# Summing the prompt's expert values by token instead of by slot in a PEER layer

## The chip, the cores and the metric

One core of one Trainium2 chip runs one decoder layer. The metric is the device time of one execution in microseconds (us); a row of times gives the median of several runs. A profile is taken of one execution, and all rows below come from it.

## What is computed

The layer is a hybrid mixer (a state-space part, windowed attention, attention to memory tokens) and then a PEER feed-forward layer, for 512 prompt tokens and 32 sample tokens of width 1024. Only the PEER part matters here. Cut from the reference:

```
q = (xc @ wq).reshape(c, PEER_HEADS, 2, PEER_HALF)          # 8 heads, two halves of 128
s1, s2 = q[:, :, 0] @ k1.T, q[:, :, 1] @ k2.T               # 128 keys each
v1, i1 = top_k(s1, 16); v2, i2 = top_k(s2, 16)
sc, ci = top_k(all 256 sums v1 + v2, 16)
expert = i1[ci // 16] * 128 + i2[ci % 16]                   # a number below 16384
gate = softmax(sc)
a = einsum('chkd,cd->chk', u_tab[expert], xc)
wgt = gate * gelu(a)
y = einsum('chk,chkd->cd', wgt, v_tab[expert])
```

Each token so has 128 slots (8 heads of 16 experts). For each slot a row of 1024 floats (4 KB) comes from the table `peer_u`, and another from `peer_v`. Both tables lie in HBM.

## The kernel before

The program runs in stages: input projection, state-space part, attention, gate, and then `experts` (the PEER part), which takes most of the time. `experts` works on five tiles in the order sample, prompt 0, 1, 2, 3: k is 0 for the sample tile and 1 to 4 for the prompt tiles of 128 tokens. The 32 sample tokens are spread so that their tile has 32 slots on 128 partitions; a prompt tile has 128 slots. `steps` lists all (tile, slot) pairs: `NS` is 32 + 4 x 128 = 544 steps, and `first` = [0, 32, 160, 288, 416, 544] says where each tile begins.

A step n stands for one slot of one tile, and in it:

- POOL (GpSimd) starts an indirect DMA that gathers 128 rows of `peer_u`, one to each partition (token), into a ring U of `RU` = 7 buffers (L1180). It waits until the dot product seven steps earlier has freed the buffer.
- DVE multiplies those rows by the normed tokens and sums each row (L1346, "the dot").
- Every 16 steps ACT applies GELU (L1417) and DVE multiplies by the gate (`weights`, L1310).
- `LAG` = 34 steps later POOL gathers the 128 rows of `peer_v` for the same slot into a ring V of `RV` = 8 buffers (L1189); it waits until the sum eight values earlier is done.
- ACT writes the slot's weights on the diagonal of a 128x128 tile (L1422, ring of 4), and TensorE (PE) multiplies this diagonal by the gathered rows, adding into one 128x1024 accumulator in PSUM (L1540): two matmuls of 128x128 weights and 512 columns, each of which the profile shows as two passes.

POOL has one instruction stream, and U and V gathers alternate in it: if one waits, all behind it wait.

The expert numbers come from routing. Every prompt tile is routed in four parts (b = 0 to 3, two heads each): PE forms queries (L1465), turns them (L1475) and scores them (L1503), ACT copies them between, and DVE runs `route` (top-k and numbers, from L1222 to L1285), in one piece between two dots. Where each part stands is set by hand, in steps: `query` gives the step of a part's queries, and `QTURN`, `SCORE`, `ROUTE`, `GATES` and others how many steps behind it each further piece comes. In this version the four parts of a tile are 8 steps apart. When a tile's sums are complete, `result` adds them to the residual (L1316), and SP stores the tile.

## Time and profile before

| | us |
|---|---|
| median of 3 runs | 1925.48 (1922.91 to 1929.19) |
| span of the profiled execution, first to last instruction | 1932.6 |
| POOL busy | 1271.4 (66%) |
| PE busy | 1477.8 (76%) |
| DVE busy | 1073.3 (56%) |
| ACT busy | 372.7 (19%) |
| software DMA queue | 571.18 MB in 156928 packets, 77.3% of the 16 engines |

The page gives no time of the profiled execution apart from its span; the span stands 7.1 us over the median of the runs (0.37%), so a time in the trace is scaled to a run by taking 7 us off. The first gather is issued at 380.92 us, so `experts` takes the last 1550 us. The busy shares are means over stages: in the long stretches between two routings PE is busy for about 75% of the time, and POOL for 76%.

### The profile page before, as it was taken

How to read it: one execution, taken by the hardware profiler on the slowest of the kernel's cores; microseconds unless marked ns; L12 is line 12 of the kernel's file. 1: busy time of each engine (PE TensorE's matmuls, PEld its weight loads, DVE VectorE, ACT ScalarE, POOL GpSimd, SP SyncE). 2: the span in 40 equal slices, each digit the busy share in tenths (PEclk: the TensorE clock that was granted, in tenths of full speed). 3: DMA queues.
4: the chain of work that ended last, by engine and by line, in shares of the span. 5: the costliest groups of instructions: out<-in, count | busy, mean ns of one | idle time of the engine just before them, and what ended most of it. 6: DMA issues, size and time to landing. Idle time of an engine off the chain costs nothing.

```text
span 1932.6 us, 14654 instructions
## 1 busy us (share of the span) xinstructions
PE 1477.8 (76%) x4385; PEld 627.3 (32%) x4385; DVE 1073.3 (56%) x2669; ACT 372.7 (19%) x891; POOL 1271.4 (66%) x1303
## 2 busy tenths in 40 slices
PE   7096478697959977777997776789867777777789
PEld 3055256242314422222442222234322222222233
DVE  4932441486785884445499444447964444444430
ACT  1023223102212211111221111112211111111111
POOL 2902820067777677777777777777777777777773
PEclk9598668899989989999998999999999999999999
DMA  7004407179999899999999999999999999999996
GB/s 304 16 24 89 139 26 319 39 247 321 342 351 381 301 346 402 410 408 409 410 336 346 361 374 372 404 410 362 347 353 374 388 410 408 409 409 409 409 402 231
DMA packets 171053, 618.32 MB, mean 320 GB/s; under 512 B 19728, under 2 KB 25184, under 8 KB 169984
## 3 DMA queue, kind: packets, MB, share of 16 engines
q0 software_dynamic: 156928, 571.18, 77.3%
q1 hardware_dynamic: 14048, 46.22, 7.0%
q8 instruction: 36, 0.59, 0.1%
q14 instruction: 41, 0.34, 0.0%
HBM read 610.52 MB, written 5.19 MB: 319 GB/s over the span
## 4 chain that ended last, share of the span: by engine, by line
PE 24%; DMA 19%; POOL 16%; DVE 15%; issue 7%; ACT 1%; DVEq 0%; ACTq 0%
PE sb_peer_acc L1540 19%; DMA sb_kept_V<-peer_v,sb_kept_expert 17%; POOL sb_peer_U L1180 9%; POOL sb_kept_V L1189 7%; DVE sb_peer_U L1346 4%; PE sb_peer_pq L1465 4%; DMA sb_peer_U<-peer_u,sb_kept_expert 1%; DVE sb_peer_hot L1281 1%; DVE sb_peer_f L1284 1%; DVE sb_peer_idx L1233 1%; DVE sb_peer_idx L1225 1%; DVE sb_peer_left L1226 1%; DVE sb_peer_val L1230 1%; DMA sb_peer_U<-peer_u,sb_peer_es 1%; DVE sb_peer_hot L1283 1%
## 5 line engine op out<-in xcount | busy, mean ns | idle before, releaser
L1540 PE MATMUL sb_peer_acc<-sb_kept_V,sb_peer_dg 128*128 128x512 f32 (+1 forms) x2176 | 1051.9, 619 | 311.7 <-DMA sb_kept_V<-peer_v,sb_kept_expert 205.1
L1346 DVE CUSTOM_DVE_ANT_0 sb_peer_U<-sb_peer_U,sb_rows_xn 128x1024 f32<-128x1024 f32 x512 | 619.6, 1223 | 546.4 <-DMA sb_peer_U<-peer_u,sb_kept_expert 536.7
L1540 PEld LDWEIGHTS sb_peer_acc<-sb_kept_V,sb_peer_dg 128*128 128x128 f32 (+1 forms) x2176 | 380.9, 189 | 958.5 <-issue 504.2
L1189 POOL DMA_INDIRECT sb_kept_V<-peer_v,sb_kept_expert x512 | 550.2, 1075 | 168.8 <-issue 93.5
L1180 POOL DMA_INDIRECT sb_peer_U<-peer_u,sb_kept_expert x512 | 522.2, 1020 | 185.0 <-issue 151.1
L1422 ACT ACTIVATE sb_peer_dg<-sb_kept_ident,sb_peer_wt 128x128 f32<-128x128 f32 (+1 forms) x544 | 210.6, 395 | 1069.8 <-PE sb_peer_acc L1540 841.4
L1180 POOL DMA_INDIRECT sb_peer_U<-peer_u,sb_peer_es x32 | 43.0, 1344 | 142.5 <-DVE sb_peer_es L1285 122.2
L1465 PE MATMUL sb_peer_pq<-sb_rows_wq,sb_peer_xnT 128*128 128x512 f32 x256 | 114.2, 599 | 1.1 <-ACT sb_peer_xnT L1374 1.1
L459 PE MATMUL sb_proj_pz<-sb_proj_w_in,sb_proj_xT 128*128 128x512 f32 (+1 forms) x192 | 73.4, 544 | 8.1 <-DVE sb_proj_xT L317 8.1
L1465 PEld LDWEIGHTS sb_peer_pq<-sb_rows_wq,sb_peer_xnT 128*128 128x128 f32 x256 | 49.0, 192 | 63.8 <-issue 62.3
L459 PEld LDWEIGHTS sb_proj_pz<-sb_proj_w_in,sb_proj_xT 128*128 128x128 f32 x192 | 37.9, 200 | 42.7 <-issue 41.1
L622 POOL MEMSET sb_rows_wq<- 16x4096 f32 x1 | 3.5, 3504 | 68.2 <-POOLq L163 68.2
L436 PE MATMUL sb_proj_pt<-sb_kept_ident,sb_proj_zn 128*128 128x128 f32 (+1 forms) x29 | 4.8, 296 | 55.8 <-DVE sb_proj_zn L425 52.6
L1346 DVE DVE_READ_ACCUMULATOR2_ANT sb_peer_a<- 128x1 f32 x544 | 44.4, 82 | 0.0
L1346 DVE CUSTOM_DVE_ANT_0 sb_peer_U<-sb_peer_U,sb_peer_xs 128x1024 f32<-128x1024 f32 x32 | 38.2, 1222 | 7.1 <-DMA sb_peer_U<-peer_u,sb_peer_es 7.0
L1189 POOL DMA_INDIRECT sb_kept_V<-peer_v,sb_peer_es x32 | 35.7, 1116 | 9.7 <-issue 9.1
L691 PE MATMUL sb_blend_pp<-sb_kept_ident,sb_rows_wq 128*128 128x128 f32 x60 | 12.8, 381 | 37.6 <-DVE sb_rows_wq L853 37.6
L632 POOL TENSOR_TENSOR sb_blend_prod<-sb_tables_A,sb_tables_W 128x64 f32<-128x64 f32 x64 | 25.4, 397 | 18.9 <-ACT sb_y_wg L941 14.0
L225 POOL TENSOR_TENSOR sb_tables_W<-sb_tables_Lrev,sb_tables_bb 128x2048 f32<-128x2048 f32 x2 | 7.7, 3872 | 37.2 <-DVE sb_tables_A L389 37.1
L1369 ACT ACTIVATE sb_peer_rowq<-sb_peer_pq 128x512 f32<-128x512 f32 x17 | 10.1, 593 | 105.3 <-PE sb_peer_pq L1465 95.5
L1035 DVE TENSOR_TENSOR sb_rows_xn<-sb_gate_yT,sb_gate_sg 128x64 f32<-128x64 f32 x32 | 5.4, 270 | 43.2 <-ACT sb_gate_sg L1022 43.2
L393 DVE TENSOR_SCALAR sb_proj_memT<-sb_proj_memT,sb_proj_g 128x256 f32<-128x256 f32 x8 | 29.4, 3740 | 0.0
(259 smaller groups left out, 1079.3 us busy)
## 6 DMA issues: line engine op xcount, KB each, us to landing
sb_peer_U<-peer_u,sb_kept_expert POOLq DMA_INDIRECT x512, 6.6
sb_kept_V<-peer_v,sb_kept_expert POOLq DMA_INDIRECT x512, 6.6
sb_proj_w_in<-w_in SPq DMA_DIRECT2D x8, 640.0 KB, 10.7
sb_kept_V<-w_out SPq DMA_DIRECT2D x1, 4096.0 KB, 13.3
sb_proj_xT<-xT SPq DMA_DIRECT2D x8, 272.0 KB, 9.6
sb_proj_x<-x_tok SPq DMA_DIRECT2D x4, 512.0 KB, 12.4
sb_proj_w_mem<-w_mem SPq DMA_DIRECT2D x1, 2048.0 KB, 19.7
sb_blend_MT<-sb_rows_wq SPq DMA_DIRECT2D x8, 256.0 KB, 10.0
```

What stands on the lines that cost most here:

```text
L393: dve.tensor_scalar(memT[:, k, :], memT[:, k, :], g1[:, 1, k:k + 1], None, ALU.mult).then_inc(s_gain, 1)
L459: mm = pe.matmul(pz[j % 2][:r, c:c + w], xT[:, k, j * P:j * P + r], w_in[:, k, c:c + w], start=(k == 0), stop=(k == KD - 1))
L632: pool.tensor_tensor(prod[:, :, :, :], A8[:, :, :, :], widen(SPv[:, :, :, j], 1, 2), ALU.mult).then_inc(s_g, 1)
L1180: pool.indirect_dma_start(U[:, n % RU, :], None, d["peer_u"], bass.IndirectOffsetOnAxis(ap=rows(n), axis=0)).then_inc(s_u[n % RU], 16)
L1189: pool.indirect_dma_start(V[:, m % RV, :], None, d["peer_v"], bass.IndirectOffsetOnAxis(ap=rows(m), axis=0)).then_inc(s_v[m % RV], 16)
L1225: dve.max_index(idx[:r, m, 0:8], val[:r, m, 0:8], sc[m])
L1226: ins = dve.match_replace(left[:r, m, :], val[:r, m, 0:8], sc[m], -BIG)
L1230: ins = dve.max(val[:r, m, 8:16], left[:r, m, :])
L1346: dve.tensor_tensor_reduce(U[:, n % RU, :], U[:, n % RU, :], x, 1.0, 0.0, ALU.mult, ALU.add, a[:, g % 2, n % GRP:n % GRP + 1]).then_inc(s_ ...
L1422: act.activation(dst, src, ACT.Copy, scale=wt[:, g % 2, n % GRP:n % GRP + 1]).then_inc(s_dg, 1)
L1465: mm = pe.matmul(pq[:r, 0, :], xnT[:, c, 0:r], K.wq[:, c, 4 * b * P:4 * (b + 1) * P], start=(c == 0), stop=(c == KD - 1))
L1540: mm = pe.matmul(acc[:r, c, :], dg[:, n % RD, 0:r], V[:, n % RV, c * 512:(c + 1) * 512], start=(s == 0), stop=(s == count[k] - 1))
```

## The change

For the sample tile nothing changes in kind. For a prompt tile the values are no longer gathered slot by slot (128 tokens on the partitions) but token by token: one gather brings the 128 rows of one token, one slot to each partition. The sum over slots then is a sum over partitions, which a matmul does with the token's 128 weights as one column. To put 128 tokens on 128 rows of the accumulator, PE's columns are used as four groups of 32: `spot` is a tile of zeros with one column of weights for each of four tokens, and a window of 32 columns of it, moved along by one for each set of four tokens, is the matmul's weight tile, so that token j * 32 + r goes to row r of group j. Four tokens take 8 matmuls of 128x32 weights and 512 columns in place of 8 matmuls of 128x128 weights.

For that the expert numbers and the weights of a tile are turned (PE transposes L1580 and L1586 of the changed file): `ef` holds the numbers as floats, `eT` the turned numbers, `wt` now the weights of a whole tile, `wT` the turned ones. A tile's weights must be complete before its first token is summed, so the values come `LAGV` = 130 steps behind the rows of `peer_u` where they came 34 behind, and the loops run to `NSTEP` = 674. POOL now waits for a sum once for every four gathers: the ring V holds two sets of four tokens, and the first gather of a set waits for the sum of the set two before. The parts of a tile's routing are moved to 24 steps apart for prompt tiles 1 to 3, and the norms of tiles 2 and 3 on ACT into the loop.

```diff
-        LAG = 34
-        WEIGH = LAG - 1
-        ROWS_OUT, QTURN, QUERY_OUT, SCORE, EXPS, ROUTE, GATES = 3, 4, 7, 8, 22, 50, 62
-        query = {(1, b): 8 * (b - 1) for b in range(1, 4)}
-        query.update({(k, b): first[k - 1] + 6 + 8 * b for k in range(2, NT) for b in range(4)})
+        LAG, LAGV = 34, SLOTS + 2
+        WEIGH = GRP + 2
+        ROWS_OUT, QTURN, QUERY_OUT, SCORE, ROUTE, EXPS, GATES = 3, 4, 6, 7, 14, 16, 24
+        query = {(1, b): 34 + 8 * (b - 1) for b in range(1, 4)}
+        query.update({(2, b): 62 + 24 * b for b in range(4)})
+        query.update({(k, b): first[k - 1] + 10 + 24 * b for k in range(3, NT) for b in range(4)})
+        NSTEP = NS + LAGV
...
+        def sums_before(m):
+            return m if m <= first[1] else first[1] + (m - first[1]) // 4
...
             def _(pool):
-                for n in range(NS + LAG):
+                for n in range(NSTEP):
...
-                    m = n - LAG
-                    if m >= 0:
+                    if 0 <= n - LAG < first[1]:
+                        m = n - LAG
...
+                    if n - LAGV >= first[1]:
+                        m = n - LAGV
+                        k, s = steps[m]
+                        if s == 0:
+                            pool.wait_ge(s_ee, k)
+                        if s % 4 == 0:
+                            pool.wait_ge(s_mm, sums_before(m - 4))
+                        t = s % 4 * NSMP + s // 4
+                        pool.indirect_dma_start(V[:, m % RV, :], None, d["peer_v"],
+                                                bass.IndirectOffsetOnAxis(ap=eT[:, k - 1, t:t + 1], axis=0)).then_inc(s_v[m % RV], 16)
...
             def _(act):
+                        act.activation(spot[:, v % RW, :, NSMP - 1], wT[:, k % 2, :].rearrange("p (j r) -> p j r", r=NSMP)[:, :, s // 4],
+                                       ACT.Copy).then_inc(s_spot, 1)
...
             def _(pe):
+                def add_tokens(m):
+                    k, s = steps[m]
+                    v, r = (m - first[1]) // 4, s // 4
+                    if s == 0:
+                        pe.wait_ge(s_y, k)
+                    pe.wait_ge(s_spot, v + 1)
+                    for j in range(4):
+                        pe.wait_ge(s_v[(m + j) % RV], 16 * ((m + j) // RV + 1))
+                    for c in range(2):
+                        for j in range(4):
+                            mm = pe.matmul(acc[j * NSMP:(j + 1) * NSMP, c, :], spot[:, v % RW, j, NSMP - 1 - r:2 * NSMP - 1 - r],
+                                           V[:, (m + j) % RV, c * 512:(c + 1) * 512], start=(r == 0), stop=(r == NSMP - 1))
+                    mm.then_inc(s_mm, 1)
```

With these numbers `route` stands at DVE's steps 16, 48, 56, 64 (tile 1), 76, 100, 124, 148 (tile 2), 184 to 256 (tile 3) and 312 to 384 (tile 4), where it stood at 16, 50, 58, 66, then 88, 96, 104, 112, then 216 to 240 and 344 to 368.

The order of POOL's gathers, where the sample's values end (rows of before; U at L1180, V at L1189):

```order
L1189 DMA sb_kept_V<-peer_v,sb_peer_es 128x1024
L1180 DMA sb_peer_U<-peer_u,sb_kept_expert 128x1024
L1189 DMA sb_kept_V<-peer_v,sb_peer_es 128x1024
L1180 DMA sb_peer_U<-peer_u,sb_kept_expert 128x1024
L1189 DMA sb_kept_V<-peer_v,sb_kept_expert 128x1024
```

and the same place of the change (U at L1189, the sample's V at L1198, the prompt's V at L1208):

```order
L1189 DMA sb_peer_U<-peer_u,sb_kept_expert 128x1024
L1198 DMA sb_kept_V<-peer_v,sb_peer_es 128x1024
L1189 DMA sb_peer_U<-peer_u,sb_kept_expert 128x1024 x97
L1208 DMA sb_kept_V<-peer_v,sb_peer_eT 128x1024
L1189 DMA sb_peer_U<-peer_u,sb_kept_expert 128x1024
```

Where U and V alternated at once, 97 gathers of U now stand in a row before the first V of the prompt.

The end of POOL's stream, before:

```order
L1189 DMA sb_kept_V<-peer_v,sb_kept_expert 128x1024
L1180 DMA sb_peer_U<-peer_u,sb_kept_expert 128x1024
L1189 DMA sb_kept_V<-peer_v,sb_kept_expert 128x1024 x35
```

and with the change:

```order
L1208 DMA sb_kept_V<-peer_v,sb_peer_eT 128x1024
L1189 DMA sb_peer_U<-peer_u,sb_kept_expert 128x1024
L1208 DMA sb_kept_V<-peer_v,sb_peer_eT 128x1024 x131
```

The run of V alone at the end grows from 35 gathers to 131.

PE's stream in the middle of a prompt tile of the change (`spot` sums at L1607, queries L1516, their turning L1526, scores L1558):

```order
L1607 MATMUL sb_peer_acc<-sb_kept_V,sb_peer_spot 32x512 x40
L1516 MATMUL sb_peer_pq<-sb_rows_wq,sb_peer_xnT 128x512 x8
L1607 MATMUL sb_peer_acc<-sb_kept_V,sb_peer_spot 32x512 x8
L1526 MATMUL sb_peer_pq<-sb_kept_ident,sb_peer_rowq 128x128 x4
L1558 MATMUL sb_peer_psc<-sb_kept_keys,sb_peer_qT 128x128 x4
L1607 MATMUL sb_peer_acc<-sb_kept_V,sb_peer_spot 32x512 x40
```

Between one part's queries and the next part's now stand six sums of four tokens (8 matmuls each), 24 steps; before it was eight sums of one slot each, 8 steps.

## Rows read from the trace of the kernel before

**Rows 1.** Busy time by stretch: PE, PEld, DVE, ACT, POOL, then PEclk, DMA share, GB/s.

```profile
1400.00:1500.00 100.00, 67.56 (x138) 24.38 (x137) 56.22 (x149) 16.62 (x40) 77.64 (x71) 0.97 0.97 364
1600.00:1700.00 100.00, 75.63 (x154) 27.20 (x155) 48.17 (x79) 15.25 (x40) 76.38 (x78) 0.98 1.03 409
```

**Rows 2.** POOL's timeline away from routing: start, us, engine, line, operation [idle before].

```profile
1700.14 0.94 POOL L1180 DMA_INDIRECT sb_peer_U<-peer_u,sb_kept_expert  x1 [0.30 <-issue]
1701.39 1.00 POOL L1189 DMA_INDIRECT sb_kept_V<-peer_v,sb_kept_expert  x1 [0.30 <-PE sb_peer_acc L1540]
1702.70 0.94 POOL L1180 DMA_INDIRECT sb_peer_U<-peer_u,sb_kept_expert  x1 [0.30 <-issue]
```

**Rows 3.** POOL's timeline among the first gathers, U alone, around the routing at step 16.

```profile
380.92 1.04 POOL L1180 DMA_INDIRECT sb_peer_U<-peer_u,sb_peer_es  x1 [122.22 <-DVE sb_peer_es L1285]
...
386.03 1.38 POOL L1180 DMA_INDIRECT sb_peer_U<-peer_u,sb_peer_es  x1 [0.30 <-issue]
...
409.58 1.43 POOL L1180 DMA_INDIRECT sb_peer_U<-peer_u,sb_peer_es  x1 [0.30 <-issue]
...
428.17 1.68 POOL L1180 DMA_INDIRECT sb_peer_U<-peer_u,sb_peer_es  x1 [11.12 <-DVE sb_peer_a L1346]
...
438.70 1.72 POOL L1180 DMA_INDIRECT sb_peer_U<-peer_u,sb_peer_es  x1 [0.30 <-issue]
```

**Rows 4.** Costliest groups, POOL's U gathers of the sample: busy, mean ns | idle before.

```profile
L1180 POOL DMA_INDIRECT sb_peer_U<-peer_u,sb_peer_es x32 | 43.0, 1344 | 142.5 <-DVE sb_peer_es L1285 122.2
```

**Rows 5.** DVE's timeline around the same routing.

```profile
412.41 0.88 DVE L1222 MAX8 sb_peer_val<-sb_peer_psc 128x8 f32<-128x128 f32 x4
...
426.67 1.22 DVE L1346 CUSTOM_DVE_ANT_0 sb_peer_U<-sb_peer_U,sb_peer_xs 128x1024 f32<-128x1024 f32 x1
...
427.82 1.22 DVE L1346 CUSTOM_DVE_ANT_0 sb_peer_U<-sb_peer_U,sb_peer_xs 128x1024 f32<-128x1024 f32 x1
```

**Rows 6.** POOL's timeline, U and V alternating: steps 216, 223, 224 and 248, tile 3's routing.

```profile
959.67 0.94 POOL L1180 DMA_INDIRECT sb_peer_U<-peer_u,sb_kept_expert  x1 [0.30 <-issue]
...
982.06 1.68 POOL L1180 DMA_INDIRECT sb_peer_U<-peer_u,sb_kept_expert  x1 [5.03 <-DVE sb_peer_a L1346]
...
988.63 1.99 POOL L1189 DMA_INDIRECT sb_kept_V<-peer_v,sb_kept_expert  x1 [0.30 <-issue]
...
1059.98 1.35 POOL L1180 DMA_INDIRECT sb_peer_U<-peer_u,sb_kept_expert  x1 [0.30 <-issue]
```

**Rows 7.** POOL's timeline at step 66, behind the sample's last value.

```profile
544.51 1.26 POOL L1180 DMA_INDIRECT sb_peer_U<-peer_u,sb_kept_expert  x1 [0.30 <-issue]
```

**Rows 8.** Issue to landing of V in us: the DMA view of 700 to 900 us, then of 1880 to 1915 us.

```profile
sb_kept_V<-peer_v,sb_kept_expert POOLq DMA_INDIRECT x77, 6.6
...
sb_kept_V<-peer_v,sb_kept_expert POOLq DMA_INDIRECT x21, 5.4
```

**Rows 9.** Sample queries in four column groups: PE's timeline, then busy and clock by stretch.

```profile
353.40 9.60 PE L1444 MATMUL sb_peer_pq<-sb_rows_wq,sb_peer_xnT 128*32 128x512 f32 x64 [0.47 <-ACT sb_peer_xnT L1374]
...
353.40:358.50 5.10, 5.10 (x24) 1.16 (x28) 0.00 (x0) 0.00 (x0) 0.00 (x0) 0.50 0.40 86
358.50:363.00 4.50, 4.50 (x44) 1.09 (x36) 0.00 (x0) 0.00 (x0) 0.00 (x0) 1.00 0.00 0
```

**Rows 10.** V alone at the end: two POOL issues, three pitches apart, and PE's weight loads.

```profile
1909.73 0.94 POOL L1189 DMA_INDIRECT sb_kept_V<-peer_v,sb_kept_expert  x1 [0.77 <-PE sb_peer_acc L1540]
1910.15 0.19 PEld L1540 LDWEIGHTS sb_peer_acc<-sb_kept_V,sb_peer_dg 128*128 128x128 f32 x1 [0.24 <-issue]
1910.58 0.19 PEld L1540 LDWEIGHTS sb_peer_acc<-sb_kept_V,sb_peer_dg 128*128 128x128 f32 x1 [0.24 <-issue]
...
1914.88 0.94 POOL L1189 DMA_INDIRECT sb_kept_V<-peer_v,sb_kept_expert  x1 [0.77 <-PE sb_peer_acc L1540]
```

**Rows 11.** The last `result` and the store.

```profile
1928.38 1.22 DVE L1316 TENSOR_TENSOR sb_kept_x<-sb_kept_x,sb_peer_acc 128x1024 f32<-128x1024 f32 x1 [33.56 <-PE sb_peer_acc L1540]
1929.62 0.33 SPq L1163 DMA_DIRECT2D out_y_p<-sb_kept_x  x1
```

More of the change, by code:

```diff
@@ L1167, in _ @@
             def _(pool):
-                def rows(n):
-                    k, s = steps[n]
-                    return K.expert[:, order[k], s:s + 1] if k else es[:, s:s + 1]
-                for n in range(NS + LAG):
+                for n in range(NSTEP):
                     if n < NS:
@@ L1323, in _ @@
                 dve.wait_ge(s_xs, 64)
-                for n in range(NS):
-                    k, s = steps[n]
-                    g = n // GRP
-                    if n % GRP == 0 and g >= 2:
-                        dve.wait_ge(s_ga, g - 1)
-                    if n >= WEIGH and (n - WEIGH) % GRP == 0:
+                for n in range(NSTEP):
+                    if n >= WEIGH and (n - WEIGH) % GRP == 0 and (n - WEIGH) // GRP < NG:
                         weights((n - WEIGH) // GRP)
@@ L1337, in _ @@
                         gates(*kb)
-                    if k and s == RESULT:
-                        result(k - 1)
+                    for k, b in due(n, EXPERTS_OUT):
+                        if b == 3:
+                            experts_by_token(k)
+                    if n == first[1] + LAG + 2:
+                        result(0)
+                    for k in range(1, NT - 1):
+                        if n == first[k + 1] + LAGV + 2:
+                            result(k)
                     if n == ROUTE0:
@@ L1343, in _ @@
                         route(*kb)
-                    dve.wait_ge(s_u[n % RU], 16 * (n // RU + 1))
-                    x = K.xn[:, order[k], :] if k else xs[:, :]
-                    dve.tensor_tensor_reduce(U[:, n % RU, :], U[:, n % RU, :], x, 1.0, 0.0, ALU.mult, ALU.add,
-                                             a[:, g % 2, n % GRP:n % GRP + 1]).then_inc(s_dot, 1)
-                for g in range((NS - 1 - WEIGH) // GRP + 1, NG):
-                    weights(g)
+                    if n < NS:
+                        k, s = steps[n]
+                        g = n // GRP
+                        if n % GRP == 0 and g >= 2:
+                            dve.wait_ge(s_ga, g - 1)
+                        dve.wait_ge(s_u[n % RU], 16 * (n // RU + 1))
+                        x = K.xn[:, order[k], :] if k else xs[:, :]
+                        dve.tensor_tensor_reduce(U[:, n % RU, :], U[:, n % RU, :], x, 1.0, 0.0, ALU.mult, ALU.add,
+                                                 a[:, g % 2, n % GRP:n % GRP + 1]).then_inc(s_dot, 1)
                 result(NT - 1)
@@ L1397, in _ @@
                 exps(1, 0)
-                norm(2)
-                norm(3)
-                for n in range(NS):
-                    k, s = steps[n]
-                    g = n // GRP
-                    if n == LAST_NORM:
-                        norm(4)
-                    if k and k + 1 < NT and s == TURN_OUT:
-                        turned_out(k + 1)
+                act.wait_ge(s_zero, 1)
+                for n in range(NSTEP + 4):
+                    if n in RESIDUAL:
+                        norm(2 + RESIDUAL.index(n))
+                    for k, b in due(n, TURN_OUT):
+                        if k >= 2 and b == 0:
+                            turned_out(k)
                     for kb in due(n, ROWS_OUT):
@@ L1500, in scores @@
                         pe.wait_ge(s_sr, part(k - 1, b) + 1)
+                        if b == 3:
+                            pe.wait_ge(s_ee, k - 1)
+                    if k >= 3 and b == 0:
+                        pe.wait_ge(s_we, k - 2)
                     for m in range(4):
@@ L1534, in _ @@
                         scores(*kb)
-                    pe.wait_ge(s_dg, n + 1)
-                    pe.wait_ge(s_v[n % RV], 16 * (n // RV + 1))
-                    if k and s == 0:
-                        pe.wait_ge(s_y, k)
-                    for c in range(2):
-                        mm = pe.matmul(acc[:r, c, :], dg[:, n % RD, 0:r], V[:, n % RV, c * 512:(c + 1) * 512],
-                                       start=(s == 0), stop=(s == count[k] - 1))
-                    mm.then_inc(s_mm, 1)
+                    for k, b in due(n, EXPERTS_TURN):
+                        if b == 3:
+                            turn_experts(k)
+                    for k in range(1, NT):
+                        if n == first[k + 1] + 3:
+                            turn_weights(k)
+                    if 0 <= n - LAG < first[1]:
+                        add_sample_rows(n - LAG)
+                    m = n - LAGV - 3
+                    if first[1] <= m < NS and m % 4 == 0:
+                        add_tokens(m)
 class Kept:
```

99 lines of the change are left out of this document (75 added, 24 removed).

## Prediction

> **What bounds the kernel now.** I read the busy time by stretch first: away from routing no engine is full, but the DMA share stands at 1.03 and 409 GB/s [rows 1]; in a stretch with routing it falls to 364 GB/s. Then POOL's timeline, since POOL issues every gather: U and V alternate back to back, an issue takes 0.94 to 1.00 us with 0.30 between, and a step (one U, one V) takes 2.56 us [rows 2]. PE is busy for 76 of 100 us there [rows 1], but it waits for V, not V for it. So the kernel's last 1550 us are 1088 gathers through one queue at 1.28 us each, and every time that POOL is late is lost. 1088 x 1.28 is 1393 us, and from 380.92 [rows 3] to the last issue at about 1915 [rows 10] it took 1534; 141 us are such losses. The change leaves the 1088 gathers and their bytes as they are. It takes work from PE, which does not end the steps, and it changes which gathers stand side by side. I cost it by stretches of POOL's stream.
>
> **What makes POOL late.** Three rows. (a) An issue that meets a running dot is drawn out. While DVE works through dots without a gap (1.15 us each [rows 5]), issues take up to 1.99 us [rows 6], which with 0.30 is two dots. With U alone in the stream, a dot for each issue, the mean is 1344 ns [rows 4]: 1.64 us per step with the 0.30, and 14 steps from 386.03 to 409.58 took 1.68 each [rows 3]. I take 1.65. Where U and V alternate there is one dot for two issues and the price is nearly nothing (1.00 for 0.94 [rows 2]). The Trainium skill's page SBUF — State Buffer, section SBUF: two separate sides, says that a DVE instruction with two SBUF inputs and a GpSimd instruction lock one another out of a shared port pair, and the loser waits for the end of the other. By that rule alone an issue could wait for anything up to a whole dot, 1.25 to 2.29 us per step, which would move the sum by -38 to +61 us; the row's mean decides.
>
> (b) A routing takes DVE 14.3 us [rows 5]. U alone: POOL stands still for 11.12 us and then issues slowly; from 409.58 to 438.70 it made ten steps in 29.1 us, 12.6 over ten at 1.65 [rows 3]. (c) U and V alternating: it waits for 5.03 us, and the four issues behind it take 1.68 and three times 1.99, 3.9 us more than four of 0.94 [rows 6]. Of these 8.9 us POOL gets about 0.9 back, its own pair of 2.50 being a little under 2.56. I take 8.0. The lower bound is that of four parts 8 steps apart, 4.6 each: 32 steps took 100.3 us for 82 [rows 6].
>
> **Stretch 1, to U's step 66.** Same gathers in the same order, routings at steps 48 and 56 for 50 and 58. It ends as before, at 544.5 us [rows 7]. The zeroing of `spot` lies under the projections.
>
> **Stretch 2, U alone, steps 66 to 162.** New: before, each of these steps had a V beside it. 96 steps x 1.65 = 158.4 us. Five routings hit POOL in it (steps 64, 76, 100, 124, 148): 5 x 12.6 = 63. It ends at 765.9. PE and ACT have little to do; turning the first tile's numbers (one transpose and a copy) is ready 90 steps before it is used.
>
> **Stretch 3, U and V, steps 162 to 544.** 382 x 2.56 = 977.9. Eight routings, 24 steps apart: 8 x 8.0 = 64. The new wait is POOL's: the first gather of a set of four tokens waits for the sum of the set two before. From that set's last gather to this issue are five steps, 12.8 us; a V lands 6.6 us after its issue [rows 8]. A sum is 16 passes. The sample's queries have that very form, four column groups of 128x32 weights and 512 columns: 64 passes in 9.60 us, with granted clock 0.50 first and then 1.00 (1.2 and 2.4 GHz) [rows 9]. At 1.00, 44 begin in 4.5 us, against 0.43 us for each pass of full width [rows 10]; so four do run side by side, and 16 take 1.7 us, at 0.50 3.4 us. PE had been idle just before those queries, and between sums it will be idle too, so I count 3.4. 6.6 + 3.4 + 0.4 for two waits' ends is 10.4, under 12.8: no wait, with 2.4 us to spare. Where a part's queries stand between two sums (16 passes of full width, 6.9 us) some of it may be used up: 10 us for all parts and the two `turn`s, between 0 and 36. Behind that wait stand U's gathers and so the dots, but nothing else comes late: `result` and the turning of the weights end before the new tile's first set has landed. The stretch ends at 1817.8.
>
> The Trainium skill's page TensorE: Matmul & The Clock Gate, section Part 3: Packing small matmuls, gives 2.38 times the speed for three column groups; carried over to four, an estimate of 3.2 times, a sum would take 2.2 us at full clock, not 1.7, and stretch 4 about 8 us more. The rows show the full four.
>
> **Stretch 4, V alone, 130 gathers.** Before it was 34, at PE's pace of 1.72 us [rows 10]. Now the wait for the set two before does bind: two sets take three pitches of 1.25 (3.74), a landing, a sum and 0.4. For the landing I take 5.9, between 5.4 at a pitch of 1.72 and 6.6 at 1.28 [rows 8]. With a sum of 1.7 that is 11.7 us for eight gathers (1.47 each), with 3.4 13.4 (1.68). I take 1.60, nearer to the half clock: 208 us, to 2025.8. Bounds: 1.28, the queue's own pace, and 1.72.
>
> **The end.** Landing, sum, `result` and store: 5.9 + 3.5 + 4.2 (1928.38 to the end of the span, 1932.6 [rows 11]) = 13.6. Sum: **2039.4 us** of span, against 1932.6, 107 us or 5.5% longer. The runs' median is 7 us under the span, so I predict **2032 us**. In short, the lag of 130 steps takes 96 pairs apart, and singles cost 1.65 + 1.60 where a pair costs 2.56 (about 67 us); five routings fall where nothing else is in the stream, and those left are no cheaper alone than close together.
>
> **The rivals.**
> - *Faster: routings cost nothing.* At 8 steps apart DVE needed 14.3 + 8 x 1.15 = 23.5 us for steps of 20.5, so it was the bound; at 24 apart it has time, and the rings carry the queue through. Then 63 + 64 us go: 1912 of span, 1905. It decides at whether POOL can still issue for 14.3 us when DVE turns to routing. Seven U buffers less the three steps that landing and dot take are four steps, 10 us, and tile 3's first routing, with nothing close before it, still shows the wait of 5.03 [rows 6]. Chance 4%.
> - *Same: a gather costs 1.28 us wherever it stands*, and a routing 8. Then stretch 2 is 122.9 + 40 and stretch 4 166.4: 1939 of span, 1932, and 1922 without the 10 us in stretch 3. Against it: rows 3 and 4. Chance 5%.
> - *Much slower: the column groups do not overlap* when each has its own gathered rows. A sum then takes 6.9 us, the wait in stretch 3 binds (13.9 for 12.8 us, for half of 95 sets: 52) and stretch 4 costs 2.12 per gather (+67): 2158 of span, 2151. Against it: rows 9, where each group has its own columns. Chance 7%.
> - *Slower: sums come late behind queries* in stretch 3, up to 36 us in place of 10 for 8 parts: 2065 of span, 2058. PE's order has six sums between parts, so each has time to recover. Chance 14%.
>
> **How the numbers follow.** The forecast has 70%. Its own spread: stretch 2 at 1.55 to 1.75 (10 each way), a routing alone 10 to 14 (-13, +7), beside V 4.6 to 8.9 (-27, +7), stretch 4 at 1.47 to 1.72 (-17, +16), queries (-10, +26): all at one end, -77 or +66. The range from 1965 to 2095 holds most of this and the fourth rival. About 0.3% is what a measurement of this kernel can tell from no change; the first rival lies beyond it on the one side, the second mostly within or above. Faster 5%, same 3%, slower 92%.
>
> **What would show it.** U's issues between steps 66 and 162 at a mean of 1.3 us and about 220 us for the stretch; steps of 2.56 after it with waits of some 5 us at each of eight routings; V alone in sets of four with a pause, 200 us or more; PE far less busy, with half clock for much of stretch 3. Wrong if stretch 2 takes under 180 us, if the routings 24 steps apart show no wait of POOL on DVE, or if the sums take 6.9 us.

## The result, and the profile after

The changed kernel takes 2050.99 us (median of 4 runs, 2042.16 to 2055.82) where the kernel before takes 1927.34 on the same chip (4 runs, 1922.91 to 1940.70). The ratio is 1.0609 (of the two medians, 1.064), 95% interval 1.0543 to 1.0675: 6.1% slower. I forecast slower, at 2032, with a range of 1965 to 2095. The profiled execution has a span of 2052.4 us and took 2054.51 us with what lies around it.

The head of the page: span, busy time by engine, and the chain that ended last by engine.

```profile
span 2052.4 us, 14047 instructions
...
PE 947.7 (46%) x4393; PEld 350.2 (17%) x4393; DVE 1075.0 (52%) x2690; ACT 204.5 (10%) x516; POOL 1285.7 (63%) x1303
...
POOL 40%; DVE 15%; issue 14%; DMA 10%; PE 4%; ACT 0%; POOLq 0%; DVEq 0%
```

The change does what it says: PE lost 530 of its 1477.8 us of busy time and ACT 168 of its 372.7. Neither was what the steps waited for. The gathers are as many as before (POOL x1303 in both), and the time is lost between them. By stretch of POOL's stream (columns as in [rows 1]): U alone, U and V with four routings, U and V without routing, V alone.

```profile
560.00:745.00 185.00, 35.00 (x85) 17.97 (x83) 162.33 (x483) 14.22 (x22) 112.69 (x87) 0.58 0.70 242
754.00:1100.00 346.00, 136.25 (x586) 38.76 (x586) 203.12 (x549) 22.73 (x60) 262.60 (x239) 0.63 0.96 360
1420.00:1800.00 380.00, 131.31 (x577) 24.68 (x577) 184.23 (x309) 7.78 (x46) 290.42 (x295) 0.52 1.02 406
1815.00:2040.00 225.00, 100.03 (x513) 20.27 (x513) 2.63 (x4) 7.20 (x35) 121.19 (x128) 0.69 0.85 300
```

The third row is the pairs' pace of [rows 1], 406 GB/s for 409, with PE busy for 35% of it. The first and the last are the price: 242 and 300 GB/s, 87 gathers in 185 us and 128 in 225.

POOL's timeline in the first (start, us, engine, line, operation, [idle before <- what ended it]), at one of its routings:

```profile
578.39 0.94 POOL L1189 DMA_INDIRECT sb_peer_U<-peer_u,sb_kept_expert  x1 [0.31 <-issue]
590.46 1.69 POOL L1189 DMA_INDIRECT sb_peer_U<-peer_u,sb_kept_expert  x1 [11.13 <-DVE sb_peer_a L1383]
592.46 1.99 POOL L1189 DMA_INDIRECT sb_peer_U<-peer_u,sb_kept_expert  x1 [0.30 <-issue]
594.75 1.99 POOL L1189 DMA_INDIRECT sb_peer_U<-peer_u,sb_kept_expert  x1 [0.30 <-issue]
```

It is [rows 3] again: POOL stands still for 11 us, then its issues take two dots. At a routing among pairs the wait is shorter, 3.88 us here and 2.70 to 5.13 at the eight of this stretch, with three of the four issues behind it drawn out, in [rows 6] all four:

```profile
1274.20 1.69 POOL L1189 DMA_INDIRECT sb_peer_U<-peer_u,sb_kept_expert  x1 [3.88 <-DVE sb_peer_a L1383]
1276.19 0.95 POOL L1208 DMA_INDIRECT sb_kept_V<-peer_v,sb_peer_eT  x1 [0.30 <-issue]
1277.44 1.97 POOL L1189 DMA_INDIRECT sb_peer_U<-peer_u,sb_kept_expert  x1 [0.30 <-issue]
1279.71 1.99 POOL L1208 DMA_INDIRECT sb_kept_V<-peer_v,sb_peer_eT  x1 [0.31 <-issue]
```

V alone at the end: the timeline of all engines, from one set's first gather (1950.16) to the first gather of the set two behind it (1964.33).

```profile
1950.16 0.94 POOL L1208 DMA_INDIRECT sb_kept_V<-peer_v,sb_peer_eT  x1 [4.68 <-PE sb_peer_acc L1607]
...
1953.91 0.94 POOL L1208 DMA_INDIRECT sb_kept_V<-peer_v,sb_peer_eT  x1 [0.30 <-issue]
...
1960.39 3.64 PE L1607 MATMUL sb_peer_acc<-sb_kept_V,sb_peer_spot 128*32 128x512 f32 x16 [5.48 <-DMA sb_kept_V<-peer_v,sb_peer_eT]
...
1964.33 0.94 POOL L1208 DMA_INDIRECT sb_kept_V<-peer_v,sb_peer_eT  x1 [4.43 <-PE sb_peer_acc L1607]
```

Two sets, eight gathers, take 14.17 us: 3.75 from the set's first issue to its last, 6.48 from there to the sum's start, 3.64 of sum, 0.30 to the next issue. That is 1.77 us for a gather. Not every sum of the stretch is that slow: the mean granted clock is 0.69, and seven of its last 34 sums ran at 1.00 and took 1.92 us. The engine waits of POOL from 1815 us on say the same (engine, line, released by: us in all, times, longest):

```profile
POOL sb_kept_V L1208 <- PE sb_peer_acc L1607: 72.4, 24, 4.7
```

**The whole difference in one table.** From POOL's timeline I add up, from step 0 to the last V, what every issue took beyond 0.95 us ("drawn out") and every idle time over 0.31 less the usual 0.30 ("waits", by what ended them). What is left is 1088 issues at 1.25 us.

| us | before | after |
|---|---|---|
| issues at 1.25 (what is left) | 1359.8 | 1361.0 |
| drawn out | 121.3 | 135.7 |
| waits for DVE (routing) | 39.9 | 96.1 |
| waits for PE (a buffer of V) | 12.9 | 65.2 |
| first U to last V | 1533.9 | 1658.0 |

(The first row of "after" holds 1.0 us of a wait for which the profile names no releaser. Not all of the drawn-out time is lost: up to 1.28 us a gather it is the pace of the transfers, as the short dots below show.) The change adds 56 us of waits for routing, 52 of waits for sums and 14 of drawn-out issues, and takes nothing off: 124 us, of which the shorter end gives 4 back.

### The profile page after: what moved, and what is told of

It is laid out like the page before. It is cut to its first block, busy times and chain, and to the rows that moved or that the text cites. A ratio compares the mean times of both kernels' runs of the same rounds, so it can differ in the third digit from the quotient of the medians.

```text
span 2052.4 us, 14047 instructions
## 1 busy us (share of the span) xinstructions
PE 947.7 (46%) x4393; PEld 350.2 (17%) x4393; DVE 1075.0 (52%) x2690; ACT 204.5 (10%) x516; POOL 1285.7 (63%) x1303
## 4 chain that ended last, share of the span: by engine, by line
POOL 40%; DVE 15%; issue 14%; DMA 10%; PE 4%; ACT 0%; POOLq 0%; DVEq 0%
POOL sb_peer_U L1189 21%; POOL sb_kept_V L1208 19%; DMA sb_kept_V<-peer_v,sb_peer_eT 5%; DMA sb_peer_U<-peer_u,sb_kept_expert 4%; DVE sb_peer_U L1383 3%; PE sb_peer_acc L1607 3%; DVE sb_peer_hot L1300 1%; DVE sb_peer_f L1303 1%; DVE sb_peer_idx L1252 1%; DVE sb_peer_idx L1244 1%; DVE sb_peer_left L1245 1%; DVE sb_peer_val L1249 1%; DVE sb_peer_hot L1302 1%; DVE sb_peer_val L1241 1%; POOL sb_kept_V L1198 1%
## 5 line engine op out<-in xcount | busy, mean ns | idle before, releaser
L1607 PE MATMUL sb_peer_acc<-sb_kept_V,sb_peer_spot 128*32 128x512 f32 x2048 | 432.9, 990 | 761.4 <-DMA sb_kept_V<-peer_v,sb_peer_eT 755.9
L1189 POOL DMA_INDIRECT sb_peer_U<-peer_u,sb_kept_expert x512 | 558.6, 1091 | 241.2 <-issue 149.9
L1208 POOL DMA_INDIRECT sb_kept_V<-peer_v,sb_peer_eT x512 | 528.3, 1032 | 222.0 <-issue 149.7
L1607 PEld LDWEIGHTS sb_peer_acc<-sb_kept_V,sb_peer_spot 128*32 128x32 f32 x2048 | 83.6, 151 | 1085.6 <-issue 1074.3
L1189 POOL DMA_INDIRECT sb_peer_U<-peer_u,sb_peer_es x32 | 40.2, 1256 | 142.5 <-DVE sb_peer_es L1308 122.2
L1345 DVE TENSOR_TENSOR sb_kept_x<-sb_kept_x,sb_peer_acc 128x1024 f32<-128x1024 f32 (+1 forms) x5 | 6.1, 1216 | 230.1 <-PE sb_peer_acc L1607 230.1
L1516 PE MATMUL sb_peer_pq<-sb_rows_wq,sb_peer_xnT 128*128 128x512 f32 x256 | 122.6, 634 | 1.1 <-ACT sb_peer_xnT L1409 1.1
L1592 PE MATMUL sb_peer_acc<-sb_kept_V,sb_peer_dg 128*32 128x512 f32 x128 | 61.2, 621 | 14.9 <-ACT sb_peer_dg L1458 8.0
L1472 ACT ACTIVATE sb_peer_spot<-sb_peer_wT 128x4 f32<-128x4 f32 x128 | 24.1, 203 | 440.9 <-PE sb_peer_acc L1607 440.7
L1516 PEld LDWEIGHTS sb_peer_pq<-sb_rows_wq,sb_peer_xnT 128*128 128x128 f32 x256 | 51.5, 207 | 76.5 <-issue 74.9
L1451 ACT ACTIVATE sb_peer_ga<-sb_peer_a 128x16 f32<-128x16 f32 x34 | 7.3, 215 | 532.3 <-DVE sb_peer_a L1383 532.3
L1526 PE MATMUL sb_peer_pq<-sb_kept_ident,sb_peer_rowq 128*128 128x128 f32 x64 | 12.3, 324 | 102.9 <-ACT sb_peer_rowq L1404 102.9
L1198 POOL DMA_INDIRECT sb_kept_V<-peer_v,sb_peer_es x32 | 38.4, 1200 | 9.7 <-issue 8.5
```

Source lines behind the costliest of these rows:

```text
L1189: pool.indirect_dma_start(U[:, n % RU, :], None, d["peer_u"], bass.IndirectOffsetOnAxis(ap=row, axis=0)).then_inc(s_u[n % RU], 16)
L1198: pool.indirect_dma_start(V[:, m % RV, :], None, d["peer_v"], bass.IndirectOffsetOnAxis(ap=es[:, m:m + 1], axis=0)).then_inc(s_v[m % RV], 16)
L1208: pool.indirect_dma_start(V[:, m % RV, :], None, d["peer_v"], bass.IndirectOffsetOnAxis(ap=eT[:, k - 1, t:t + 1], axis=0)).then_inc(s_v[m ...
L1472: act.activation(spot[:, v % RW, :, NSMP - 1], wT[:, k % 2, :].rearrange("p (j r) -> p j r", r=NSMP)[:, :, s // 4], ACT.Copy).then_inc(s_s ...
L1516: mm = pe.matmul(pq[:r, 0, :], xnT[:, c, 0:r], K.wq[:, c, 4 * b * P:4 * (b + 1) * P], start=(c == 0), stop=(c == KD - 1))
L1592: mm = pe.matmul(acc[:NSMP, c, :], dg[:, m % RD, :], V[:, m % RV, c * 512:(c + 1) * 512], start=(m == 0), stop=(m == first[1] - 1))
```

## The experiments

Stretches are numbered as in the prediction, by POOL's issues: 2 from U's step 66 to 162, 3 to the last U, 4 to the last V. The single runs beside an experiment have a kernel before of 1934.19 us (first four) and of 1945.11 (next four); the last four stand beside 17 runs of it, 1921.73 to 1945.54, median 1928.24. So a single time tells some 20 us apart, and I go by the stretches.

**The lag alone, with sums slot by slot.** Numbers, weights and gathers are not turned; everything else is the change's.

```diff
-                        pool.wait_ge(s_mm, sums_before(m - 4))
+                        pool.wait_ge(s_mm, m - RV + 1)
...
-                                                bass.IndirectOffsetOnAxis(ap=eT[:, k - 1, t:t + 1], axis=0)).then_inc(s_v[m % RV], 16)
+                                                bass.IndirectOffsetOnAxis(ap=K.expert[:, order[k], s:s + 1], axis=0)).then_inc(s_v[m % RV], 16)
...
-                        mm = pe.matmul(acc[j * NSMP:(j + 1) * NSMP, c, :], spot[:, v % RW, j, NSMP - 1 - r:2 * NSMP - 1 - r],
-                                           V[:, (m + j) % RV, c * 512:(c + 1) * 512], start=(r == 0), stop=(r == NSMP - 1))
+                        mm = pe.matmul(acc[:, c, :], dg[:, m % RD, :], V[:, m % RV, c * 512:(c + 1) * 512],
+                                       start=(s == 0), stop=(s == count[k] - 1))
```

> The change with its lag of 130 steps and its routing 24 steps apart, but the values gathered and summed slot by slot as before (128x128 diagonals, a ring of eight freed one by one). If the lag is what costs (theory), taking pairs of gathers apart costs the same whatever the form of the sum: U alone from step 66 to 162 about 209 us, the stretch with U and V about 1050, V alone at PE's 1.72 us for 130 gathers, 224, and 18 behind it: a span of 2050 us, within 20 of the change. If the form costs (rival: gathers by token, sets of four, sums at half clock), most of the 120 us goes: 1930 to 1960 us.

It took 2053.65 us, span 2051.6, against 2052.4 of the change. Stretches 2 to 4 took 206.5, 1055.8 and 222.6 us (209.1, 1054.3, 230.1 with the change). By stretch, U alone and V alone:

```profile
560.00:745.00 185.00, 31.18 (x81) 16.36 (x79) 162.31 (x483) 14.22 (x22) 112.27 (x86) 0.58 0.69 239
1815.00:2040.00 225.00, 221.95 (x516) 97.85 (x517) 4.14 (x8) 51.67 (x130) 121.90 (x129) 1.00 0.87 311
```

In V alone PE is now busy for 222 of 225 us and sets the pace at 1.72, the pitch of [rows 10]; with sums by token a landing and a sum in turn set 1.77. The change's new form of sum is worth nothing here, and costs little: with it V alone is 7.5 us longer and the end 4 us shorter. The time comes from the lag of 130 steps and the routing that goes with it.

**Dots of stretch 2 cut to 64 columns.** Sums over 64 of 1024 columns in steps 66 to 161, so that a dot is short.

```diff
+                        w = 64 if 66 <= n < 162 else D
-                        dve.tensor_tensor_reduce(U[:, n % RU, :], U[:, n % RU, :], x, 1.0, 0.0, ALU.mult, ALU.add,
+                        dve.tensor_tensor_reduce(U[:, n % RU, 0:w], U[:, n % RU, 0:w], x[:, 0:w], 1.0, 0.0, ALU.mult, ALU.add,
```

> The change, but in steps 66 to 161 the dot takes 64 of 1024 columns (so the first prompt tile's weights are not those of the reference). If running dots draw out POOL's issues (theory), U alone between two routings goes at 1.25 to 1.28 us per step where it went at 1.4 to 1.67, the routings' waits stay at about 11 us, and the stretch from step 66 to 162 takes about 177 us in place of 209. If a gather alone in the stream is slow by itself (rival: landing, ring of seven, DMA), it stays at 200 to 210.

It took 2018.66 us; stretch 2 took 175.1 for 209.1. POOL's groups between 560 and 745 us (busy, mean ns | idle before), first of the change, then of this kernel:

```profile
L1189 POOL DMA_INDIRECT sb_peer_U<-peer_u,sb_kept_expert x87 | 115.4, 1326 | 79.9 <-DVE sb_peer_a L1383 55.8 <-issue 24.1
```

```profile
L1189 POOL DMA_INDIRECT sb_peer_U<-peer_u,sb_kept_expert x100 | 95.8, 958 | 84.7 <-DVE sb_peer_a L1384 59.7 <-issue 25.0
```

The mean of an issue falls from 1326 to 958 ns, the drawn-out time from 35.5 to 0.9 us: it is the dots, and nothing of the gathers, that draws POOL's issues out. The waits for routing stay as they are (53.3 and 54.2 us).

**PE kept busy in V alone.** Four matmuls into an unused bank behind each sum.

```diff
+                        if n >= NS + 8 and n < NSTEP:
+                            for f_ in range(FILL):
+                                pe.matmul(psc[:, 2, :], K.ident[:, :], xs[:, 0:512], start=True, stop=True)
```

> The change, with four further matmuls of 128x128 weights and 512 columns behind each sum in the stretch of V alone, into a PSUM bank that nobody reads: PE has no long idle time there, and the granted clock should stand at 1.00. If the sum at half clock is part of the cycle of two sets (theory: 3.75 of issues, 6.45 landing, 3.64 sum, 0.33), the sum takes 1.9 us and the cycle 12.4 in place of 14.2: 1.55 us per gather, the stretch 202 us in place of 229, the span about 2025. If the clock is covered (rival: the landing alone sets the pace), no change: 229 and 2052.

It took 2045.44 us; stretch 4 took 209.1 for 230.1. That is not the 202 expected: the first four sums of the stretch stand before the added matmuls and still take 3.3 to 3.64 us. Busy time there, and one sum (in the change 3.64 us, above):

```profile
1815.00:2030.00 215.00, 177.55 (x761) 58.89 (x753) 8.79 (x14) 7.21 (x35) 128.47 (x137) 0.94 0.93 335
...
1904.58 1.92 PE L1608 MATMUL sb_peer_acc<-sb_kept_V,sb_peer_spot 128*32 128x512 f32 x16 [0.99 <-DMA sb_kept_V<-peer_v,sb_peer_eT]
```

The granted clock is 0.94 for 0.69, a sum takes 1.92 us for 3.64, and a cycle of two sets 12.5 for 14.17: the 1.7 us come off the cycle in full. So the half clock costs 21 us of stretch 4, and more work on PE makes that stretch shorter. The whole gained only 9 us, since stretches 2 and 3 came out 5 and 6 us longer in this execution.

**A third set of V buffers in V alone.** U's ring is free by then; four of its seven buffers serve as the third set.

```diff
+        def place(v, j):
+            key = nth[v, j][0]
+            return (V[:, key, :], s_v[key]) if key < RV else (U[:, key - RV, :], s_w[key - RV])
...
-                            pool.wait_ge(s_mm, sums_before(m - 4))
+                            pool.wait_ge(s_mm, first[1] - 4 + 4 * (v == 1) if at[v] is None and v < 2 else first[1] + at[v] + 1 if at[v] is not None else first[1])
+                            if seat[v] == 2:
+                                pool.wait_ge(s_dot, NS)
```

> The change, with a third set of four buffers in the stretch of V alone (four of U's, which are free by then). If the wait for the set two before binds there (theory), three sets in flight need 14.2 / 3 = 4.7 us per set, less than the 5.0 of four issues, so the queue's own pace of 1.25 to 1.28 us returns: 130 gathers in 163 to 168 us in place of 229, span about 1990. If rows gathered by token come slower from HBM or land slower (rival), the stretch keeps more than 200 us.

It took 1989.69 us. Stretch 4 took 176.6 us for 230.1, a little more than expected, since its first sets still lack the third seat; the waits for PE in it fall from 65.2 to 11.7 us. Behind those first sets a gather comes about every 1.29 us, at 409 GB/s. The wait for the set two before is thus nearly the whole excess of V alone over that pace: 54 of the change's 120 us hang on eight buffers being one set too few once nothing else is in the stream.

**The change with routing in three pieces**, 4 steps apart (`best`, `sums`, `numbers`), with the exponentials, the gates and the turning of the numbers moved back by 4 to 8 steps.

```diff
-                    for kb in due(n, ROUTE):
-                        route(*kb)
+                    for kb in due(n, ROUTE + 8):
+                        numbers(*kb)
+                    for kb in due(n, ROUTE + 4):
+                        sums(*kb)
+                    for kb in due(n, ROUTE):
+                        best(*kb)
```

> The change, with each routing from the second part of tile 1 on cut into three pieces (about 5.2, 3.2 and 6.1 us) that stand four dots apart. If a routing costs what DVE's uninterrupted work takes beyond what the rings hold (theory), beside V no piece makes POOL wait (the 2.7 to 5.1 us at each of eight routings go, and part of the slow issues): the stretch with U and V about 1025 us in place of 1057; with U alone POOL waits for some 1 to 3 us per piece in place of 11 to 12 per routing: about 180 in place of 209. Span about 1990. If DVE's total work is what counts (rival), the pieces change nothing: 2050.

It took 2023.05 us: 28 less than the change, half of what I had expected. In stretch 3 the waits for DVE go from 26.4 to 2.5 us, and the stretch from 1054.3 to 1032.5. Stretch 2 barely moves (202.9 for 209.1, its waits 45.0 us in 14 pieces). There DVE itself is nearly full: 96 dots of 1.15 and five routings of 14.3 are 182 us of the 203. With U alone each gather brings a dot and leaves little room for a routing, and pieces of this size did not hide it; beside V the same routing has two gathers to one dot.

**The kernel before, with its routing in three pieces and the parts 24 apart.** The edit of `route` as above, with `EXPS` and `GATES` moved behind it, tile 1's parts 10 steps apart, and:

```diff
-        query.update({(k, b): first[k - 1] + 6 + 8 * b for k in range(2, NT) for b in range(4)})
+        query.update({(k, b): first[k - 1] + 6 + 24 * b for k in range(2, NT) for b in range(4)})
```

> The kernel before, with the routings of tiles 2 to 4 at 24 steps apart (tile 1: 10) and cut into the same three pieces four steps apart. Theory as for the change: sixteen routings at some 7 us each are most of what the stretch loses over 2.56 us per step; in pieces beside V they cost about 2: 1860 to 1880 us. Rival (total work of DVE, or the drawn-out issues alone): 1915 to 1930.

It took 1920.54 us, in the rival's range and far from mine. Behind step 66 the waits for DVE are gone, but drawn-out issues grew from 94.7 us (steps 66 to the last U) to 108.2. The timeline shows why. First the kernel before in its steady state: the dot that runs beside the first two issues of [rows 2], at 1700.14 and 1701.39.

```profile
1700.35 1.22 DVE L1346 CUSTOM_DVE_ANT_0 sb_peer_U<-sb_peer_U,sb_rows_xn 128x1024 f32<-128x1024 f32 x1 [1.33 <-DMA sb_peer_U<-peer_u,sb_kept_expert]
```

And this kernel, 9 us behind the last piece of a routing (which ended at 986.3), one dot and the two issues around it:

```profile
995.55 0.95 POOL L1180 DMA_INDIRECT sb_peer_U<-peer_u,sb_kept_expert  x1 [0.30 <-issue]
996.32 1.23 DVE L1350 CUSTOM_DVE_ANT_0 sb_peer_U<-sb_peer_U,sb_rows_xn 128x1024 f32<-128x1024 f32 x1 [1.89 <-DMA sb_peer_U<-peer_u,sb_kept_expert]
996.80 1.57 POOL L1189 DMA_INDIRECT sb_kept_V<-peer_v,sb_kept_expert  x1 [0.30 <-issue]
```

In the steady state the dot starts 0.21 us behind the start of U's issue, which is not drawn out by it, and ends 0.18 us into V's issue, which takes 1.00. After a disturbance the dot starts 0.77 us behind the start of U's issue and ends 0.75 into V's, which takes 1.57. In both cases V's issue ends 0.82 us behind the dot's end. So the price of a step is set by where in the step the dot stands (its phase), and the steps fall back into the cheap phase only slowly: V's issues take 1.45, 1.57, 1.23, 0.98, 1.37, 1.06, 1.54 in the seven steps from 993 us on. Over all routings of this kernel they average 1.15 us in steps 4 to 15 behind the last piece, and 0.97 from step 24 on. Every piece of routing starts that anew.

**The kernel before with whole routings 24 apart** (the diff just shown, alone).

> The kernel before with only the routings of tiles 2 to 4 moved to 24 steps apart, each still in one piece. Theory: alone or close together a routing of 14.3 us loses 7 to 8.5 us, so twelve of them change by 0 to 18 us: 1925 to 1945. Rival (the spacing is a gain, since DVE no longer falls behind): 1880 to 1900.

It took 1970.95 us, above both ranges: 26 more than the kernel before beside it and 25 more than the slowest of its 17 other runs. Stretch 3 took 1064.6 for 1037.1, with 81.9 us drawn out for 68.4 and 27.8 of waits for 15.1. So in the kernel before the change's spacing is a loss of its own: I read it that parts that stand close share one disturbance. The change shows its part of it: its stretch 3 takes 17 us more than the same steps before (1054.3 for 1037.1), with the old sums too (1055.8). The other 106 us lie in stretches 2 and 4, where the same 227 gathers took 439.2 us for 333.3.

**The kernel before with routing in six pieces**, two steps apart.

```diff
+                PIECES = [best, best_again, sums, numbers, lambda k, b: number_of(k, b, 0), lambda k, b: number_of(k, b, 1)]
...
+                    for i, piece in reversed(list(enumerate(PIECES))):
+                        for kb in due(n, ROUTE + 2 * i):
+                            piece(*kb)
```

> As the kernel before in three pieces, but in six of 1.9 to 3.2 us, two steps apart, the first routing of tile 1 too. Each piece fits in what DVE has free in two steps (2 x 1.4 us), so DVE makes no runs of dots without a gap and issues are not drawn out: 1840 to 1860 us. Rival (three pieces already gave what the rings can hide): no faster than those.

It took 1926.75 us, no better than three pieces, as the rival had it: no waits for DVE behind step 66, 113.1 us drawn out. Expected was less than 1860; what I had taken for routing's own cost is the dots' phase.

**The kernel before with every dot cut to 64 columns** (the edit of stretch 2, in all steps).

```diff
+                    w = 64
```

> The kernel before with every dot of the loop over 64 of its 1024 columns (so the values get other weights, and the sums differ from the reference's); gathers, their bytes, routing and sums are those of before. My theory: of the time that the 1088 gathers take over 1.28 us each, most is issues of POOL that meet a dot, and routing's share is only DVE's own 14 us. With dots of some 0.1 us DVE is free but for routing, which the seven U buffers cover to 5 us at most: about 100 of the 141 us go, 1800 to 1840 us where the kernel before takes 1930. Rival, that DMA or the gathers' own pace at their landing is what is lost near a routing: the dots do not matter and it stays above 1890.

It took 1861.31 us, 67 less than before and 21 more than the upper end of what I had expected. POOL's groups from 525 to 1776 us:

```profile
L1180 POOL DMA_INDIRECT sb_peer_U<-peer_u,sb_kept_expert x478 | 452.8, 947 | 187.8 <-issue 122.2 <-DVE sb_peer_a L1347 65.6
L1189 POOL DMA_INDIRECT sb_kept_V<-peer_v,sb_kept_expert x477 | 452.1, 948 | 159.6 <-issue 118.9 <-PE sb_peer_acc L1541 39.8 <-DVE sb_peer_a L1347 0.9
```

Of 121.3 us of drawn-out issues 2.7 are left: the theory's main point holds in all stretches. But 46 us of it turn up as waits (DVE from 39.9 to 58.3, PE from 12.9 to 40.2). The transfers are why. Two windows of this kernel behind its last routing, each with busy time, PEclk, DMA share and GB/s, then V's gathers and their time from issue to landing:

```profile
1375.00:1425.00 50.00, 37.77 (x79) 13.03 (x78) 4.76 (x40) 9.47 (x23) 37.81 (x41) 1.00 1.03 410
sb_kept_V<-peer_v,sb_kept_expert POOLq DMA_INDIRECT x21, 7.2
...
1675.00:1725.00 50.00, 37.93 (x78) 13.17 (x78) 4.63 (x39) 8.06 (x21) 37.77 (x40) 1.00 1.03 410
sb_kept_V<-peer_v,sb_kept_expert POOLq DMA_INDIRECT x20, 16.8
```

POOL issues a gather every 1.25 us here, but the DMA engines move 410 GB/s, which is 512 KB in 1.28 us, as they did with full dots (409 in [rows 1]). So each gather lands a little later behind its issue, 16.8 us in place of 7.2, until buffers come free too late and POOL waits. In none of these runs do 50 us of gathers move over 411 GB/s. The floor of the queue is thus 1088 x 1.28 = 1393 us, as the prediction had it, and V's 1.00 us in the steady state costs nothing. From the first U to the last V the kernel before takes 1534 us and this one 1461: of the 141 us above the floor the full dots cost 73. A loss that goes is not the time that is gained.

**Two versions that may beat both.** The kernel before with routing in three pieces again, timed, and the same with the parts 12 apart.

```diff
-        ROWS_OUT, QTURN, QUERY_OUT, SCORE, EXPS, ROUTE, GATES = 3, 4, 7, 8, 22, 50, 62
-        query = {(1, b): 8 * (b - 1) for b in range(1, 4)}
-        query.update({(k, b): first[k - 1] + 6 + 8 * b for k in range(2, NT) for b in range(4)})
+        ROWS_OUT, QTURN, QUERY_OUT, SCORE, EXPS, ROUTE, GATES = 3, 4, 7, 8, 30, 50, 72
+        query = {(1, b): 10 * (b - 1) for b in range(1, 4)}
+        query.update({(k, b): first[k - 1] + 6 + 12 * b for k in range(2, NT) for b in range(4)})
```

> The kernel before with each routing in three pieces of about 5 us, 4 steps apart, and a tile's parts 24 steps apart, timed against the kernel before. From the single look: 1 to 1.3% faster, 1900 to 1910 us for 1927. The rival, that the single look on another chip misled: no difference beyond 0.3%.

> As the last, but a tile's parts 12 steps apart in place of 24. My theory: POOL's issues are drawn out from the first piece of a routing until about ten steps behind the last one, when dot and issue have locked again; with parts 24 apart that is some 18 of 24 steps four times (72 steps a tile), with parts 12 apart one stretch of about 56 steps. At about 0.9 us a step that is 14 us less per tile, for three tiles 30 to 40 us: 1870 to 1885 us. Rival: with 12 steps between routings DVE has 28 us of work in steps of 30.7, the queue falls behind and POOL waits again: no faster than 24 apart, or slower.

24 apart: 1921.65 us, ratio 0.9963 to the kernel before, 95% interval 0.9930 to 0.9996. The gain is small, a little beyond the rival's 0.3%, and the interval only just leaves out no gain; the single time had shown more. 12 apart: 1908.48 us (6 runs), ratio 0.9885, interval 0.9833 to 0.9938, 1.2% faster than the kernel before and 13 us faster than 24 apart. V's issues between step 66 and the last U, first 24 apart, then 12:

```profile
L1189 POOL DMA_INDIRECT sb_kept_V<-peer_v,sb_kept_expert x475 | 517.0, 1088 | 144.7 <-issue 107.3 <-PE sb_peer_acc L1544 37.5
```

```profile
L1189 POOL DMA_INDIRECT sb_kept_V<-peer_v,sb_kept_expert x476 | 497.8, 1046 | 145.0 <-issue 93.8 <-PE sb_peer_acc L1544 51.2
```

The mean of V's issues is 1046 ns for 1088, the drawn-out time 82.9 us for 102.2, and neither kernel waits for DVE. Fewer disturbed steps cost less, as the theory had it; the gain is under half of the 30 to 40 us that I had worked out, so the count of "ten steps until the phase locks" is too coarse.

**The change with both repairs**, the third set and the three pieces: the two diffs above together.

> The change with both repairs at once: a third set of V buffers where V runs alone, and each routing in three pieces. They act in different stretches, so their gains should add: third set 2052 to 1990, pieces 2052 to 2023, together 1955 to 1970 us. That would still be slower than the kernel before (1927 to 1945 on these chips), since U alone between steps 66 and 162 and V alone behind step 544 still cost more than pairs. Rival, that the lag of 130 steps costs nothing once its two visible waits are gone: at or under 1930.

It took 1971.04 us, 80 less than the change, 1 us over the range that I had given, and its span of 1969.2 is still 37 over that of the kernel before. What remains lies mainly in stretch 2: 44.9 us of waits for DVE and 41.6 drawn out in 206.6 us. V alone costs 178.6 us for 131 gathers, which are 168 at 1.28.

## Why the prediction was right

| us of span | predicted | after |
|---|---|---|
| stretch 1, to U's step 66 | 544.5 | 545.1 |
| stretch 2, U alone | 221.4 | 209.1 |
| stretch 3, U and V, to the last U | 1049.3 | 1054.3 |
| stretch 4, V alone, to the last V | 210.6 | 230.1 |
| the end | 13.6 | 13.9 |
| sum | 2039.4 | 2052.4 |

(The predicted stretches 3 and 4 are divided here at the last U, one step earlier than in the text.)

- **What bounds the kernel: POOL's stream of gathers, not PE.** Right. The same lag with the old sums ends within 1 us of the change. The 1.28 us a gather was right as well, as the pace of the transfers.
- **Stretch 2.** Right in kind, 12 us too long. The dots cost 34 us (209.1 to 175.1) where 1.65 for 1.25 us made 38. A routing costs 11 us, not 12.6: the five waits are 7.56, 11.13, 11.22, 12.49 and 12.48. I had counted the slow issues behind a wait once in the 12.6 and again in the mean of 1.65.
- **Stretch 3.** Right, by two errors that cancel. The steady rows give 380 us for 295 gathers, 2.576 a step; for 381 steps that is 981.4, and the remaining 72.9 are 9.1 for each of eight routings where I took 8.0. The 10 us for sums behind queries did not come: POOL never waited for PE in it for over 0.31 us. That the sum of the three came out so close is luck. PE ran at a granted clock of 0.52 between routings, as the sums' price assumed.
- **Stretch 4.** The mis-sized term, 19.5 us short. The cycle was the one that I had written down, but I put its sum between 1.7 and 3.4 us and took 1.60 for a gather. In the cycle shown above the sum took 3.64, at half clock, and began 6.48 behind the set's last issue, where I took 5.9 for the landing, between the two of [rows 8]. The half clock alone gives 1.68 by my own working, and I had no row for going below it: PE idles in every cycle, and the kept-busy run shows what that costs.
- **7 us off for the median.** This profiled execution stands 1.4 us over the median of the runs, not 7. That is 6 of the 19 us between 2032 and 2051; the other 13 are the span's, 2052.4 for 2039.4.
- **The rivals.** "Routings cost nothing" at 24 apart: no, they still show the wait, and the kernel before with that spacing is slower. "A gather costs 1.28 wherever it stands": no, stretch 2 took 209.1 us where this rival had 163, and stretch 4 230.1 where it had 166. "Sums come late behind queries": no, POOL did not wait for a sum in stretch 3. "The column groups do not overlap": no, 16 passes in 1.92 us at full clock, against 6.9.

The Trainium skill's page SBUF — State Buffer, section SBUF: two separate sides, has the loser of the shared port pair wait until the other's whole instruction is over. For an issue that finds a dot running the trace agrees: V's issue ends 0.82 us behind the dot's end in the cheap phase and in the dear one, and with short dots the issues take 947 ns. For a dot that begins during an issue the trace shows no wait: the dots that began 0.21 and 0.77 us into U's issue took their usual 1.22 and 1.23 us, and those issues their plain 0.94 and 0.95.

The estimate that I worked out from the page TensorE: Matmul & The Clock Gate, section Part 3: Packing small matmuls, was 2.2 us for a sum at full clock, for 1.7 from rows of before. The chip took 1.92 at full clock, between the two. At the half clock, which decided, it took 3.64, for which the rows had given 3.4.

Three things were not tried. No run holds the dot's phase fixed by itself, so that the slow return to the cheap phase is seen in timelines and agrees with the spacing runs, but has not been undone alone. No run has the change's lag with routings 8 steps apart, so that in stretch 2 the lag and the spacing are not told apart. And no run shortens the lag of the change by letting a tile's values begin before all its weights are there.

## What to carry to other kernels

When two streams share one queue and one of them is shifted far behind the other, cost the stretches in which each runs alone: whatever hid beside the partner (here a dot for every second gather, a routing beside V, a landing and a sum beside U) stands bare there. Before crediting an engine with saved work, ask whether anyone waits for it; here PE lost a third of its busy time, and its lower load brought the half clock, which made its latency longer just where that had become the bound. Split the excess over the queue's own pace into drawn-out issues and waits by releaser, and cut what a stretch shows most of, but expect part of the one to turn up as the other. And look at the time from issue to landing: where it grows from gather to gather, the transfers set the pace, whatever the issuing engine does.

## What the runs showed of the hardware that I had not expected

- **The pace of 1.28 us for a gather of 512 KB is that of the transfers, and POOL is only just ahead of it.** With short dots an issue takes 947 ns and 0.30 follows, 1.25 us in all, and still the DMA engines moved 410 GB/s; the landing went from 7.2 to 16.8 us instead.
- **An issue is drawn out by a dot that is already running when it begins**, to 0.82 us behind the end of that dot, or of the next one where dots follow without a gap. In the trace of the kernel before, 420 of the 428 issues of over 0.96 us began during a dot; the other eight met other DVE instructions. The other way round neither pays: where a dot began during an issue that had found none running, the median issue took 0.94 us and the median dot 1.22.
- **Spacing work apart can cost more than bunching it**: the same routings of 14.3 us cost 26 us more at 24 steps from each other than at 8 (one run), and in three pieces 13 us more at 24 than at 12.
